# Four edits to the order of small work in a two-layer hybrid decoder step: decay sums inside a tile, gate weights behind a copy, operand splits by head, mix blocks ahead of weights

## The edit

Four edits, the same in both layers.

1. TensorE's four decay matmuls move from the gap behind rotary tile 0 to a place inside rotary tile 1, after its fifth k; ScalarE's six operations on them move from the end of its t=0 to t=1, behind the copy of that tile's index score.
2. In attention, the `next_tile` of a gate tile that is finished in a step is called one step later, behind the `probT` copy.
3. `bsplit` works one head (128x544) at a time: for n=2 on ScalarE at tiles 2 to 5 and on VectorE at 3 to 6, for n=0 at 8 to 11 and 9 to 12, for n=1 four in a row. TensorE, and SyncE ahead of the reload of `x`, wait for the last head.
4. `mixed(t - 17)` stands ahead of `next_tile` on ScalarE, and `mixed(7)` ahead of it at t=23.

```diff
+        def inside(t, k):
+            if k == 3 and t < 12:
+                prompt_scores(t)
+            elif (t, k) == (1, 4):
+                decay_sums()
         for t in range(16):
...
-                       between=(lambda k: prompt_scores(t) if k == 3 else None) if t < 12 else None)
+            dense_tile((nm, h), h % 2, f'{nm}{h // 2}', h % 2, g.uhi, g.ulo, between=lambda k: inside(t, k))
             if t == 0:
                 turn(X[1], 'w_sel', NS, P, [g.w_of[:, :]], NS)
-                decay_sums()
...
+            if t == 1:
+                decay_sums()
...
             if t == 0:
                 copy_out(X[1], 'w_sel', lambda x: [(g.w_sel[:, :], x[:, 0:NS])])
-                decay_sums()
...
                 copy_out(X[2 + j % 2], ('pT', j), lambda x: [(g.probT[j % 2][:, 0:n], x[:, 0:n])])
+                for t in range(GATE_DONE['att', i - 2] // 2, GATE_DONE['att', i - 1] // 2):
+                    next_tile(f'gate{GATES[t][0]}{GATES[t][1]}', GATES[t][2])
...
-            gates(('att', i))
+            gates(('att', i), weights=False)
...
-            act(g.bhi[n == 2][:, :, :], outs[n][:, :, :]).then_inc(act_out.sem, act_out.next(('bsplit', n)))
+            act(g.bhi[n == 2][:, h, :], outs[n][:, h, :]).then_inc(act_out.sem, act_out.next(('bsplit', n, h)))
...
             act(s, s, ACT.Sigmoid).then_inc(act_out.sem, act_out.next(('sig', t)))
+            if t >= 17:
+                mixed(t - 17)
+            if t == len(GATES) - 1:
+                mixed(KD - 1)
             next_tile(f'br{n}{d}', j)
...
-            if t == 2:
-                bsplit(2)
-            if t == 7:
-                bsplit(0)
-            if t >= 17:
-                mixed(t - 17)
-        mixed(KD - 1)
+            if 2 <= t < 6:
+                bsplit(2, t - 2)
+            if 8 <= t < 12:
+                bsplit(0, t - 8)
```

More of the change, by code:

```diff
@@ L901, in _ @@
             if t == 16:
-                sp.wait_ge(act_out.sem, act_out.at(('bsplit', 0)))
-                sp.wait_ge(vec_out.sem, vec_out.at(('bsplit', 0)))
+                sp.wait_ge(act_out.sem, act_out.at(('bsplit', 0, H - 1)))
+                sp.wait_ge(vec_out.sem, vec_out.at(('bsplit', 0, H - 1)))
                 kept(sp)
@@ L1147, in decay_sums @@
             mm.then_inc(X[0].filled, 1)
+        def inside(t, k):
[3 more added lines that the diff above has]
+                decay_sums()
         for t in range(16):
             nm, h = ('rq', 'rk', 'rv', 'rg')[t // H], t % H
-            dense_tile((nm, h), h % 2, f'{nm}{h // 2}', h % 2, g.uhi, g.ulo,
-                       between=(lambda k: prompt_scores(t) if k == 3 else None) if t < 12 else None)
+            dense_tile((nm, h), h % 2, f'{nm}{h // 2}', h % 2, g.uhi, g.ulo, between=lambda k: inside(t, k))
             if t == 0:
@@ L1573, in _ @@
             if d == 0 and i == 0:
-                pe.wait_ge(act_out.sem, act_out.at(('bsplit', n)))
-                pe.wait_ge(vec_out.sem, vec_out.at(('bsplit', n)))
+                pe.wait_ge(act_out.sem, act_out.at(('bsplit', n, H - 1)))
+                pe.wait_ge(vec_out.sem, vec_out.at(('bsplit', n, H - 1)))
             dense_tile(('br', n, d, i), i, f'br{n}{d}', i, g.bhi[n == 2], g.blo[n == 2])
@@ L1697, in _, with gates @@
         turned = [0]
-        def gates(spot):
-            while turned[0] < GATE_DONE[spot]:
+        def gates(spot, halves=None, weights=True):
+            while turned[0] < (GATE_DONE[spot] if halves is None else halves):
                 t, half = divmod(turned[0], 2)
@@ L1711, in gates @@
                     ac.dma_start(g.scratch_g[t], out[:, :]).then_inc(st_gate[t % 2].sem, st_gate[t % 2].next(GATES[t], 16))
-                    next_tile(f'gate{n}{d}', i)
+                    if weights:
+                        next_tile(f'gate{n}{d}', i)
                 turned[0] += 1
@@ L1990, in _ @@
                                                             head_view(x[:, 0, :], P))])
-            gates(('att', i))
+            gates(('att', i), weights=False)
+        for t in range(GATE_DONE['att', len(steps)] // 2, GATE_DONE['att', len(steps) + 1] // 2):
+            next_tile(f'gate{GATES[t][0]}{GATES[t][1]}', GATES[t][2])
         ac.wait_ge(st_kv.sem, st_kv.at('v'))
@@ L2077, in _, with bsplit @@
         outs = (g.out_dn, g.out_ret, g.out_att)
-        def bsplit(n):
-            if n == 1:
+        def bsplit(n, h):
+            if n == 1 and h == 0:
                 ac.wait_ge(pe_out.sem, pe_out.at(('ds', DB - 1)))
-            elif n == 2:
+            elif n == 2 and h == 0:
                 ac.wait_ge(vec_out.sem, vec_out.at(('dout', 3)))
@@ L2086, in bsplit @@
                 ac.wait_ge(st_dn.sem, st_dn.at(2))
-            else:
+            elif h == 0:
                 ac.wait_ge(PJ[1].filled, PJ[1].at(('br', 1, 3, 1)))
-            act(g.bhi[n == 2][:, :, :], outs[n][:, :, :]).then_inc(act_out.sem, act_out.next(('bsplit', n)))
+            act(g.bhi[n == 2][:, h, :], outs[n][:, h, :]).then_inc(act_out.sem, act_out.next(('bsplit', n, h)))
             ac.wait_ge(act_out.sem, act_out.count)
@@ L2134, in _ @@
                                                      for h in range(H)])
-                bsplit(1)
+                for h in range(H):
+                    bsplit(1, h)
             if c < 4:
@@ L2682, in _, with bsplit @@
         outs = (g.out_dn, g.out_ret, g.out_att)
[L2684 to L2687, removed]
+        def bsplit(n, h):
+            ve.wait_ge(act_out.sem, act_out.at(('bsplit', n, h)))
+            tt(g.blo[n == 2][:, h, :], outs[n][:, h, :], g.bhi[n == 2][:, h, :].bitcast(F32), ALU.subtract).then_inc(
+                    vec_out.sem, vec_out.next(('bsplit', n, h)))
             ve.wait_ge(vec_out.sem, vec_out.count)
@@ L2900, in _ @@
                 ve.wait_ge(vec_out.sem, vec_out.count)
[L2901 to L2904, removed]
+            if 3 <= i < 7:
+                bsplit(2, i - 3)
+            if 9 <= i < 13:
+                bsplit(0, i - 9)
             if i >= 17:
```

## The computation

```
u = rms(x)
(dn_q,k,v, dn_z, dn_b, dn_a, r_q, r_k, r_v, r_g, a_q, a_k, a_v, i_q, i_k, i_w, gate) = split(u @ w_in)
o_a = gated delta rule (q, k, v from a short convolution; decay g = -exp(a_log) * softplus(dn_a + bias),
      summed inside each chunk; beta = sigmoid(dn_b)), normed, times silu(dn_z)
o_b = retention (rotary r_q, r_k; r_v; fixed decay per head), normed, times silu(r_g)
o_c = softmax attention over the keys that an index score I = sum_h w * relu(i_q . i_k) picks
h = x + (sigmoid(gate_0) * (o_a @ w_br0) + sigmoid(gate_1) * (o_b @ w_br1) + sigmoid(gate_2) * (o_c @ w_br2)) @ w_o
y = h + (silu(conv(f_gate)) * conv(f_val)) @ w_down,   f = rms(h) @ w_up
```

## Baseline

| | |
|---|---|
| median of 3 runs | 2690.62 us (2685.22 to 2697.19) |
| the profiled execution | 2689.5 us, of which the span from first to last instruction is 2687.6 us |
| mean granted TensorE clock | 0.986 |
| TensorE busy | 2578.0 us (96% of the span), 21242 matmuls |
| VectorE, ScalarE, GpSimd busy | 1408.0, 1139.4, 1039.5 us |

### Its profile

How to read it: one execution, slowest core, us unless ns; L and a number is a source line. 1 busy time by engine, 2 the same in 40 slices (tenths; PEclk the granted TensorE clock), 3 DMA queues, 4 the chain that set the end, 5 groups by cost and what they waited for, 6 DMA issues and landing times.

```text
span 2687.6 us, 54037 instructions
## 1 busy us (share of the span) xinstructions
PE 2578.0 (96%) x21242; PEld 2397.4 (89%) x21242; DVE 1408.0 (52%) x2253; ACT 1139.4 (42%) x2232; POOL 1039.5 (39%) x1276
## 2 busy tenths in 40 slices
PE   6999989999999999999999999999999999999999
PEld 5888988888879989999988989788988899999998
DVE  4386666642335676235345957575433365751552
ACT  4541444452225455245454324445322354552553
POOL 2332322322114656555434323133311165654553
PEclk8998999999999999999999999999999999999999
DMA  6323225537636433332333233353565562323322
GB/s 204 95 79 112 93 82 172 154 128 215 205 113 218 154 81 85 85 98 79 98 112 93 72 107 97 112 171 113 176 207 177 155 222 79 88 77 96 95 71 72
DMA packets 386602, 332.04 MB, mean 124 GB/s; under 512 B 54462, under 2 KB 326560, under 8 KB 385838
## 3 DMA queue, kind: packets, MB, share of 16 engines
q10 hardware_dynamic: 261076, 186.25, 23.3%
q1 hardware_dynamic: 125274, 142.34, 17.4%
HBM read 283.46 MB, written 45.07 MB: 122 GB/s over the span
## 4 chain that ended last, share of the span: by engine, by line
PE 77%; DVE 11%; DMA 5%; ACT 4%; issue 2%; SPq 1%; POOL 1%; ACTq 0%; DVEq 0%
PE big L949 53%; PE aux L1030 4%; PE big L941 2%; PE big L943 2%; PE big L942 2%; PE aux L1333 2%; DVE mx L2385 1%; PE big L1394 1%; PE big L1310 1%; PE aux L1460 1%; DMA d_mt<-scratch_m 1%; DMA r_sin<-in_state_ret 1%; DVE sel L2387 1%; DMA d_pad<-in_cache_v 1%; DMA d_pad<-in_state_dn 1%
## 5 line engine op out<-in xcount | busy, mean ns | idle before, releaser
L931 POOL TENSOR_TENSOR w_lo<-w_raw,w_hi 128x256 fp32r<-128x256 f32 x1272 | 1039.3, 847 | 1624.7 <-ACT w_hi L1639 1624.6
L949 PE MATMUL big<-uhi,w_hi 128*128 128x272 f32 x3104 | 679.8, 300 | 26.1 <-DVE ulo L2357 12.5
L949 PE MATMUL big<-uhi,w_lo 128*128 128x272 f32 x3104 | 646.9, 290 | 0.0
L949 PE MATMUL big<-ulo,w_hi 128*128 128x272 f32 x3104 | 645.2, 289 | 0.0
L949 PEld LDWEIGHTS big<-uhi,w_hi 128*128 128x128 f32 x3104 | 490.1, 190 | 84.5 <-issue 61.0
L949 PEld LDWEIGHTS big<-ulo,w_hi 128*128 128x128 f32 x3104 | 492.4, 190 | 0.0
L949 PEld LDWEIGHTS big<-uhi,w_lo 128*128 128x128 f32 x3104 | 490.1, 191 | 0.0
L1639 ACT ACTIVATE w_hi<-w_raw 128x1024 fp32r<-128x1024 f32 (+3 forms) x358 | 341.6, 954 | 245.6 <-PE big L949 186.8
L941 PE MATMUL big<-uhi,w_hi 128*128 128x272 f32 x768 | 244.1, 318 | 11.4 <-ACT gate_out L1639 11.4
L943 PE MATMUL big<-uhi,w_lo 128*128 128x272 f32 x768 | 223.0, 290 | 0.0
L942 PE MATMUL big<-ulo,w_hi 128*128 128x272 f32 x768 | 222.2, 289 | 0.0
(11 more groups left out here) (397 smaller groups left out, 3856.6 us busy)
## 6 DMA issues: line engine op xcount, KB each, us to landing
w_raw<-in_w_in ACTq DMA_DIRECT2D x68, 1024.0 KB, 5.6
w_raw<-in_w_up ACTq DMA_DIRECT2D x88, 512.0 KB, 5.2
kpage<-in_cache_k SPq DMA_DIRECT2D x128, 256.0 KB, 2.7
w_raw<-in_w_down ACTq DMA_DIRECT2D x32, 704.0 KB, 4.5
d_conv<-in_cache_v SPq DMA_DIRECT2D x64, 256.0 KB, 3.1
d_pad<-in_cache_v SPq DMA_DIRECT2D x64, 256.0 KB, 3.0
scratch_g<-gate_out ACTq DMA_DIRECT2D x48, 272.0 KB, 2.5
sig<-scratch_g SPq DMA_DIRECT2D x48, 272.0 KB, 4.2
```

The costliest lines, as they stand in the source:

```text
L931: part = po.tensor_tensor(low[:, ks], whole[:, ks], high[:, ks].bitcast(F32), ALU.subtract)
L949: mm = pe.matmul(out[:, half, 0:HT], w, x[:, half * HT:half * HT + HT], start=first, stop=last)
```

## On the chip

Faster: a run takes 0.7% less time than it did.

The changed kernel takes 2671.39 us (median of 5 runs, 2668.39 to 2676.18) against 2690.62 before (5 runs, 2684.47 to 2697.19). The ratio is 0.993, 95% interval 0.9909 to 0.9952: faster by 13 to 24 us. The forecast was 2670.0, in a range of 2661 to 2680.

The account below looks back on a forecast made before the run. TensorE was taken to bound the kernel, leaving some 110 us of idle time plus low-clock time. Gains 8.6 + 6.8 + 2.2 + 1.9 = 19.5 us took 2689.5 to 2670.0, range 2661 to 2680.

Parts of the forecast that it names:

- 11.6 of idle time: TensorE idle time saved at all four places: 3.7 us decay sums, 3.8 attention, 2.2 branch split, 1.9 mix.
- 7.9 of clock: Lower-clock loss taken back: 4.9 us at the decay sums and 3.0 behind attention steps 6 and 14.
- the index turn: Turn of the index keys after rotary tile 1: due at 82.4, sixteenth page lands at 79.4, 3 us left.
- Its clock part, 4.9: Decay sums, both layers: of the 8.6 us gain, 4.9 from rotary tile 1 no longer running at 1.2 GHz.
- The 3.0 us of clock: Attention: low clock behind step 14 of layer 0 (1.50 us) and step 6 of layer 1 (1.46) taken back.
- I take nothing: Branch stage: later reload of x delays tile 16's gate, product done about 881.1, tile 18 due 881.9; no cost counted.
- the stated end of 2 us: Branch stage: the other end for the later reload of x and tile 16's gate, 2 us lost in each layer.
- The split's own cost: Branch split by head: ScalarE 2.6 us against 2.02, VectorE 4.1, costed at nothing; 3.4 back if ScalarE's excess fell on TensorE.
- No clock gain: Rival: thin work, not the wait, lowers the clock; only idle time gained, 11.6 us, 2677.9 us; chance 0.14.
- the two cases: Rival on four retention sequences: fast in both layers, 2662.9 us, chance 0.13; slow in both, 2677.1, chance 0.12.
- The branch stage: Rival: it gives back the split's 3.4 us, or 2 us per layer for tile 16's gate; about 2673.7; chance 0.09.
- The slower case: Rival: all 16 retention sequences at the low clock, 29.7 us more, 2699.7 us in total; chance 0.04.

## Looking back

### Why the prediction was right, and where it wasn't

**The time** was right, but of its two parts only one was: the sum took 11.6 of idle time and 7.9 of clock. The runs tell them apart, since each run lists its mean clock. Over 57 runs of the kernel before the mean is 0.9862, over 11 of the changed kernel 0.9876. At two levels, 1.00 and 0.50, that is 2 × 0.0138 × 2685 = 74 us low, against 2 × 0.0124 × 2669 = 66; by the spread of the runs the 8 us are uncertain by some 5. The traces say the same, 71 against 63. The retention sequences say what a low us costs: 7.07 for 17 us, 0.42. So the clock gave an estimated 8 × 0.42 = 3.4 us, less than half of 7.9. The step that failed is the one that took the clock at the places of edits 1 and 2 as a gain of the whole.

Without the clock the places gave, in the first trace, 3.7 us of the wait for g, 0.9 at the sums, 3.0 in attention (4.0 of `probT` less 1.0 of `norm`), 1.4 in the branch stage and 2.8 in the mix: 11.8, against 11.6. With the clock that is 15.2. The gain was 18 to 19 us by the two ratios of the changed kernel, with intervals from 13 to 24; the 3 us between aren't traced. So it is partly luck that the forecast came within 1.4 us of the median: a clock term 4.5 us too large stands against a gain of which some 3 us have no known source.

**Edit 1:** the wait and the index turn came out as worked out: TensorE reached the sums 2.5 us after g and the turn didn't wait for pages. At the place it gave 4.8 us per layer instead of 4.3; the term kept the sums at 1.31 us, which they took while the clock had already fallen (0.50 from 76.20 on the earlier trace rows); inside a tile at full clock they cost about 7.84 − 6.99 = 0.85. Its clock part, 4.9, was taken from an execution that was low for longer than most: five of eight such places lost 1.4 to 2.0 us less.

**Edit 2:** the shift of 0.96 per step is there: waits of 0.81 and 1.15 are left, and 4.0 us are gone from the list against 3.8. About 1 us came back in waits for `norm`, which the prediction didn't name: VectorE's norm needs the exponent's sum, too. The 3.0 us of clock were had at the places.

**Edit 3:** the gate came 1.4 us earlier and the wait at tile 5 went in the changed trace, as forecast, but the branch stage gained 1.4 us there, not 2.2. The step "I take nothing" for the reload of `x` failed in layer 1: 0.72 us, within the stated end of 2 us. The split's own cost stayed hidden; a head took 0.66 us on ScalarE and 1.00 on VectorE. The rule of the Trainium skill (ScalarE: Activation LUTs, Rules for kernel authors) gives an estimate of 0.75 a head; it is stated for an operation whose bias is a pointer operand, and this copy is given none. The measured rows decide.

**Edit 4** gave 2.8 us where 1.9 were forecast, and no wait followed: the term counted only the idle time of the waits.

**The rivals.** "No clock gain" was half right, in a form that wasn't written: the clock stays up at the places, and about half of what is saved comes back at others. What decides where is open. Low stretches stand behind the gate wait of 1.91 us at 561 in all other traces, but not in that of the kernel before, which has the same wait. Retention ran neither wholly fast nor slow: 28.8 us for both layers in the changed trace against 33.0, so between the two cases. The branch stage gave 0.8 us back, not 3.4 or more. The slower case did not come near.

### What to carry to other kernels

Where an engine waits for a copy, look at what stands ahead of that copy in its producer's queue: moving a weight tile, and then a gate copy, behind it took 8 us of waits for the copy from TensorE (7 net, with what came back for `norm`) without removing any work. Take the idle time as the gain; of the clock that the stalls seemed to cost, this case gave back less than half, and the mean clock over many runs said so where one trace didn't. One trace is one draw: that of before had the long low stretches at both decay places and in retention, and lacked one that all other traces have. Where runs differ by more than an edit is worth, the length of the stage itself, taken from several traces, can weigh it.

### What the runs showed of the hardware

The granted clock fell behind each wait of 1.26 to 1.86 us with four thin matmuls after it (8 of 8), behind the wait of 1.78 us alone in 1 of 2, and in 0 of 2 behind the thin matmuls without it, where a wait of 1.03 us came after them. Taking these away, with the longer waits in attention, lowered the mean time at 1.2 GHz only from 74 to 66 us. Runs of one kernel differ by up to 28 us (2676.14 to 2704.29 in 35 runs of the kernel before), so that an edit of 2 us can be read from a trace but not from the times.
